# Input and mix blocks transposed by DMA instead of TensorE in the main part of a hybrid decoder layer

### Which function is being tuned?

```python
h = rmsnorm(x, norm_g[l])
proj = jnp.einsum('bsd,de->bse', h, w_in[l])          # 1024 -> 2816 columns
aq, ak, av, az, rq, rk, rv, rz = jnp.split(proj, cuts, axis=-1)
a = sliding_window_attention(aq, ak, av, att_sinks[l]) * silu(az)   # 8 heads, 2 KV heads, window 128
r = retention(rq, rk, rv, ret_gn_g[l]) * silu(rz)     # 4 heads, chunks of 128, state carried over chunks
mix = jnp.concatenate([a, r], axis=-1)                # (B, S, 1024)
x = x + jnp.einsum('bse,ed->bsd', mix, w_out[l])
return rmsnorm(x, final_g)
```

### What does the change do?

For main chunks from the third on (NPE = 2) the stage T issues one DMA transpose from hh to hT, SBUF to SBUF, in place of eight TensorE transposes and a copy; the first two main chunks and the prefix keep TensorE. M is a DMA transpose for all main chunks. T is asked for at the beginning of a step and M of a chunk ahead of the step's work; O moves from two to three steps behind its chunk, and the store becomes a stage of its own, one step behind O. In the list scheduler the new transfers carry costs of their own and a lead of 120 in place of 250.

```diff
@@ -24,11 +24,13 @@
 NEG = -30000.0
 ATT_SCALE = 64 ** -0.5
 SCHEDULE = True
+SP_LEAD, TR_LEAD = 250, 120
+NPE = 2
 DEFAULT_OPTS = dict(
     pools={"A": [0, 1, 2, 7], "B": [3, 4, 5, 6]},
-    order=[("load", -9, -4), ("tload", -3, -4), ("GF", 2, None), ("PV", None, 1),
-           ("OR", None, 1), ("KV", None, 1), ("O", None, 2), ("G", 1, None), ("R", None, 0), ("SC", None, 0),
-           ("T", -2, None), ("P", -1, -1), ("scT", None, 0), ("P2", -1, -1), ("M", None, 1), ("T", None, -2),
+    order=[("T", None, -1), ("load", -9, -3), ("tload", -3, -4), ("M", None, 2), ("store", None, 4), ("GF", 2, None),
+           ("PV", None, 1), ("OR", None, 1), ("KV", None, 1), ("O", None, 3), ("G", 1, None), ("R", None, 0), ("SC", None, 0),
+           ("T", -2, None), ("P", -1, -1), ("scT", None, 0), ("P2", -1, -1),
            ("GT", 1, None), ("front", -4, -3)],
     window=64,
     urgency=True,
@@ -183,6 +185,8 @@
                         c = max(0.058, n / 2160.0) + (0.024 if n == 256 else 0.0)
                     elif e == "sp":
                         c = 0.45
+                        if "sp" in op.cost:
+                            continue
                         out = kw["out"]
                         op.cost["dma"] = out.shape[0] * free_size(out) * 4 / 310e3
                     else:
@@ -211,6 +215,7 @@
         self.bin_us = bin_us
         self.bias = bias or {}
         self.bias_pre = bias_pre or {}
+        lead = {id(o): TR_LEAD if "sp" in o.cost else SP_LEAD for o in self.streams["sp"]}
         self.estimate_costs()
         allops = {}
         for st_ in self.streams.values():
@@ -224,7 +229,7 @@
         for o in reversed(allops):
             if o.eng == "sp":
                 sp_urg = min(sp_urg, o.urg)
-                o.urg = max(0, sp_urg - 250)
+                o.urg = max(0, sp_urg - lead[id(o)])
             for d in o.deps:
                 if o.urg < d.urg:
                     d.urg = o.urg
@@ -677,7 +681,14 @@
                          engines=(opts["hscale_main"] if is_main(c) else opts["hscale_pre"])),
               reads=[b_xs[sx], b_stat[st]], writes=[b_hh[hx(c)]])
 
+    def dma_tr(out, in_, b_out, b_in, q):
+        S.add("sp", lambda e: e.dma_start_transpose(out=out.rearrange("p (k t) -> p k t", k=8), in_=in_),
+              reads=[b_in], writes=[b_out], dmaq=q, cost={"sp": 1.25, "dma": 4.0})
+
     def st_T(c):
+        if c >= NP + NPE:
+            dma_tr(hT[c % 2][:], hh[hx(c)][:], b_hT[c % 2], b_hh[hx(c)], f"th{c % 2}")
+            return
         bank, bb = alloc("A")
         pb = bank.bitcast(BF16)
         for kb in range(8):
@@ -994,17 +1005,10 @@
 
     def st_M(c):
         s2 = c % 2
-        bank, bb = alloc("A")
-        pb = bank.bitcast(BF16)
-        for kb in range(8):
-            S.add("pe", lambda e, kb=kb: e.transpose(pb[:, kb * 128:(kb + 1) * 128],
-                                                     mix[s2][:, kb * 128:(kb + 1) * 128], ident_bf[:]),
-                  reads=[b_mix[s2], b_const], writes=[bb])
-        S.add(cp(mixT[s2][:], pb[:, 0:1024]), reads=[bb], writes=[b_mixT[s2]])
+        dma_tr(mixT[s2][:], mix[s2][:], b_mixT[s2], b_mix[s2], f"tm{s2}")
 
     def st_O(c):
         s2, sx = c % 2, c % NX
-        m = c - NP
         for half in range(2):
             bank, bb = alloc("A")
             for kb in range(8):
@@ -1027,6 +1031,9 @@
         S.add("dve", lambda e: e.scalar_tensor_tensor(out=yy[s2][:], in0=yy[s2][:], scalar=st[:, 2:3], in1=fg_rep[:],
                                                       op0=ALU.mult, op1=ALU.mult),
               reads=[b_yy[s2], b_stat2[s2], b_constB], writes=[b_yy[s2]])
+
+    def st_store(c):
+        s2, m = c % 2, c - NP
         S.add("sp", dma(out_d[m * CH:(m + 1) * CH, :], yy[s2][:]), reads=[b_yy[s2]], dmaq=f"st{s2}")
 
     def run_stage(name, c):
@@ -1077,10 +1084,12 @@
             st_M(c)
         elif name == "O":
             st_O(c)
+        elif name == "store":
+            st_store(c)
 
     order = opts["order"]
     t_first = min(o for n, o, m in order if o is not None)
-    for t in range(t_first, NT + 3):
+    for t in range(t_first, NT + 5):
         if t == t_first:
             load_wk(0)
             load_wk(1)
@@ -1099,13 +1108,9 @@
                     if t == min(c + 3, NP):
                         run_stage(name, c)
                 continue
-            if off_pre is not None and 0 <= t - off_pre < NP:
+            if off_pre is not None and 0 <= t - off_pre < NP + (NPE if name in ("load", "front", "T") else 0):
                 run_stage(name, t - off_pre)
-            if name == "load":
-                for c in range(NP, NT):
-                    if t == c + (off_pre if c - NX < NP else off):
-                        run_stage(name, c)
-            elif off is not None and t - off >= NP:
+            if off is not None and t - off >= NP + (NPE if name in ("load", "front", "T") else 0):
                 run_stage(name, t - off)
 
     if SCHEDULE:
```

More of the change, by code:

```diff
@@ L447, in build_program @@
     den, b_den = slots("den", 2, [128, 16], F32)
-    tmpa, b_tmpa = slots("tmpa", 1, [128, 512], F32)
     gns, b_gns = slots("gns", 2, [128, 12], F32)
@@ L483, in alloc_pair @@
         return ps_all[:, i * 512:(i + 2) * 512], [b_bank[i], b_bank[i + 1]]
-    qnames = ["pe", "act", "dve", "pool", "const", "constB", "cs0", "cs1", "dkt"]
+    qnames = ["pe", "act", "dve", "pool", "const", "constB", "cs0", "cs1", "dkt", "th0", "th1", "tm0", "tm1"]
     qnames += [f"ws{i}" for i in range(NST)]
```

### Where does the old version spend its time?

The page is one execution under the profiler, slowest core; times in us unless marked ns, Lnnn a source line. Parts: engine busy times, 40 slices in busy tenths (PEclk is TensorE's granted clock), DMA queues, the critical chain, the costliest instruction groups (busy, mean ns, idle before and its releaser), DMA issues.

```text
span 709.0 us, 17169 instructions; the slowest of 8 cores (705.6 to 709.0 us)
## 1 busy us (share of the span) xinstructions
PE 625.7 (88%) x5480; PEld 394.1 (56%) x5555; DVE 567.1 (80%) x1201; ACT 435.4 (61%) x767; POOL 196.2 (28%) x253
## 2 busy tenths in 40 slices
PE   0597786988999999999999999999999999999983
PEld 0464564555665565665655655656556655656641
DVE  0787787446888888888888888878889788888895
ACT  3777667644666666556665566666666666666652
POOL 3634242101222222222232222232222222322231
PEclk9998899999999999999999999999999999999998
DMA  7999979600112312202232131221203221200002
GB/s 234 320 334 328 300 210 321 218 16 1 61 45 89 108 33 98 93 3 99 83 118 75 38 114 67 85 76 49 101 32 120 76 76 63 89 31 31 31 32 89
DMA packets 23847, 77.76 MB, mean 110 GB/s; under 512 B 3152, under 2 KB 3536, under 8 KB 23760
## 3 DMA queue, kind: packets, MB, share of 16 engines
q1 hardware_dynamic: 23760, 76.67, 32.2%
HBM read 59.88 MB, written 16.78 MB: 108 GB/s over the span
## 4 chain that ended last, share of the span: by engine, by line
PE 76%; DVE 8%; issue 6%; DMA 4%; ACT 3%; POOL 1%; DVEq 0%; SPq 0%; POOLq 0%; ACTq 0%
PE ps L691 33%; PE ps L1011 14%; PE ps L697 10%; PE ps L684 4%; PE ps L854 3%; PE ps L931 3%; PE ps L887 2%; DMA wstage<-w_r 2%; PE ps L1000 2%; DVE gate L817 1%; DMA wstage<-w_o 1%; POOL stat L673 1%; PE ps L873 1%; PE ps L741 1%; PE ps L977 1%
## 5 line engine op out<-in xcount | busy, mean ns | idle before, releaser
L691 PE MATMUL ps<-Wa,hT 128*128 128x512 bf16 (+2 forms) x1000 | 168.1, 318 | 10.1 <-ACT hT L505 4.6
L691 PEld LDWEIGHTS ps<-Wa,hT 128*128 128x128 bf16 x1032 | 90.1, 101 | 66.7 <-issue 9.0
L1011 PE MATMUL ps<-Wo,mixT 128*128 128x512 bf16 x481 | 109.0, 379 | 11.5 <-DVE den L894 8.1
L691 PE MATMUL ps<-Wb,hT 128*128 128x512 bf16 x512 | 115.7, 379 | 0.0
L863 POOL TENSOR_SCALAR_AFFINE_SELECT PT<-PT 128x1024 bf16<-128x1024 bf16 x63 | 75.6, 1201 | 126.1 <-ACT PT L857 124.3
L987 POOL TENSOR_TENSOR gns<-gns,neghalf 128x4 f32<-128x4 f32 x32 | 33.7, 1052 | 205.3 <-DVE stat L670 114.4
L1011 PEld LDWEIGHTS ps<-Wo,mixT 128*128 128x128 bf16 x512 | 48.4, 98 | 65.1 <-issue 11.9
L691 PEld LDWEIGHTS ps<-Wb,hT 128*128 128x128 bf16 x512 | 48.8, 98 | 53.1
L857 ACT ACTIVATE PT<-ps,negC 128x1024 bf16<-128x1024 f32 x64 | 70.9, 1111 | 0.7 <-PE ps L697 0.2
L667 ACT ACTIVATE junk<-xs 128x1024 bf16<-128x1024 f32 x64 | 67.1, 1048 | 4.7 <-DMA xs<-x_all 3.4
L697 PEld LDWEIGHTS ps<-hT,Wb 128*128 128x128 bf16 x1024 | 61.2, 99 | 7.2 <-issue 0.7
(11 more groups left out here) (126 smaller groups left out, 1135.6 us busy)
## 6 DMA issues: line engine op xcount, KB each, us to landing
xs<-x_all SPq DMA_DIRECT2D x64, 512.0 KB, 8.4
out<-yy SPq DMA_DIRECT2D x32, 512.0 KB, 3.0
wstage<-w_r SPq DMA_DIRECT2D x16, 640.0 KB, 11.3
tb<-tabs SPq DMA_DIRECT2D x32, 256.0 KB, 4.4
wstage<-w_o SPq DMA_DIRECT2D x8, 512.0 KB, 8.5
wstage<-w_k SPq DMA_DIRECT2D x2, 512.0 KB, 6.7
gate<-cs_pre SPq DMA_DIRECT2D x2, 512.0 KB, 12.4
fg_rep_s<-fg_rep SPq DMA_DIRECT2D x1, 512.0 KB, 7.9
```

Of the source, the lines that this page charges most:

```text
L691: S.add("pe", lambda e, kb=kb: e.matmul(bank[:, c0:c0 + n], lhsT=hT[c % 2][:, kb * 128:(kb + 1) * 128], rhs=W[:, kb, w0:w0 + n], start=(kb ...
L1011: S.add("pe", lambda e, kb=kb, bank=bank, half=half: e.matmul(bank[:, 0:512], lhsT=mixT[s2][:, kb * 128:(kb + 1) * 128], rhs=Wo[:, kb, hal ...
```

### How fast was the old version?

| | |
|---|---|
| time, median of 3 runs | 709.88 us (709.41 to 710.18) |
| profiled execution, its own time | 710.5 us |
| span of the profiled core (all cores) | 709.0 us (705.6 to 709.0) |
| busy share PE / DVE / ACT / POOL | 88% / 80% / 61% / 28% |
| chain that ended last | PE 76%, DVE 8%, issue 6%, DMA 4%, ACT 3% |
| lines of the transposes in that chain | L684 4%, L1000 2% |
| mean granted TensorE clock, core 0 | 0.977 of full speed |

### What happened to the run time?

The kernel now needs 3.5% less time.

The changed kernel takes 0.9646 of the time before (95% interval 0.9621 to 0.9670): 684.0 and 685.7 us against a median of 710.03 us, about 25 us less. Two more of its runs (703.1 and 703.2 us) had two cores of one die at a granted clock of 0.93 and are left out of every comparison here, which is why the plain median of its four runs, 694.41 us, lies higher.

A forecast was written before the change was run, and what follows sets the result against it. TensorE was taken to set the pace in the main part, busy for 192.02 of 200 us and 276.23 of 290 us. The sum was 709.9 - 27 - 8 + 4 = 679 us, with a range of 668 to 700.

The forecast's parts named there:

- TensorE time for the transposes: Main chunks: 30 input and 32 mix blocks leave TensorE at 0.44 us each, 62 x 0.44 = 27 us less.
- the PSUM copies and the waits tied to them: 62 PSUM evacuations and two banks per chunk go, with most VectorE waits; 0.2 to 0.3 us a chunk, 8 us.
- a longer tail: End of kernel: the projection's later step and the last mix's landing add about 4 us.
- a chunk for 16.7 us: Main part before the change: six chunks in 100 us, TensorE computing about 15.9 us of each and idle 0.8.
- the TensorE waits ahead of the input's transposes: Input stage: TensorE's 0.85 us wait for a VectorE evacuation should mostly go, within the 8 us term.
- The branch on which the time ends on the other side: DMA queue: a transpose holding it 8 us or more sets the pace, about 800 us; chance of slower 0.16.
- the forecast's 9 us for both: DMA queue: both transposes of a chunk take 9 us beside 3.3 us already busy, fitting a 15.7 us chunk.

### Why was the prediction right, and which terms were mis-sized?

The forecast was 679 us, from 709.9 - 27 - 8 + 4: 27 us of TensorE time for the transposes, 8 us for the PSUM copies and the waits tied to them, 4 us of a longer tail. About 685 us were measured (ratio 0.9646).

**The main cause is as forecast: the kernel is faster because TensorE, busy for 96% of the main part, no longer spends 0.44 us on each of 62 blocks.** With the DMA transposes kept and 62 groups of idle transposes (of a constant, read by nobody) put back on TensorE, without any copies, the kernel took as long as before (ratio 1.0004, interval 0.9991 to 1.0017). In its main stretch the 60 groups that lie there cost 26.5 us of TensorE's busy time, 0.442 us each; the forecast had read 0.44 from the distance between two groups, not from the 0.61 us that the row shows as their length. The Trainium skill, "VectorE: DVE Perf Modes", section "Rules for kernel authors", advises TensorE for a 128x128 transpose when PSUM will do as its destination, and a DMA transpose otherwise. Here the blocks were wanted in SBUF and TensorE was the bound, and the trace agrees with the second choice, by 25 us.

**The terms, read from the traces of the kernel before and after.** On core 3, whose span fell by 25.6 us:

| term | forecast, us | measured, us |
|---|---|---|
| TensorE's time for the transposes | -27 | -24.6 |
| copies and the waits tied to them | -8 | -0.5 |
| tail | +4 | +4.4, of which 3.45 is a projection that left the main stretch |
| beginning of the first main chunk | none | -1.4 |

- TensorE's time: the main stretch has 28.1 us less of it, 3.45 of them the projection. At the full clock the 60 groups are worth 26.5 us (above); core 3 lost part of that again at the lower clock (last section).
- The waits: **this is the term that was mis-sized most.** Of the forecast's 8 us, 0.5 appeared as less idle time of TensorE in its main stretch (19.3 to 18.7 us). With the transposes by DMA and idle ones on TensorE, so without the copies, the idle time was 15.0 us (core 6). With the idle ones taken out too, TensorE came sooner to PSUM banks that VectorE had not yet read, and waited for 18.7 us. On cores with the full clock the stretch therefore fell by 22.8 us for 26.5 us less work.
- The tail: 29.1 us where there were 24.7, as forecast. Since 3.45 us of it are taken from the main stretch, the move itself costs only about 1 us.
- The beginning: not in the forecast, and less than the cores differ among themselves (134.3 to 140.1 us in the changed kernel).

So 679 us came near because the largest term was right, not because the 8 us were. The forecast also took a chunk for 16.7 us, 15.9 of them work and 0.8 waiting; 543.9 us for 31 chunks are 17.5 us, 16.9 of them work and 0.6 waiting. The sum does not rest on that, but there was less waiting to gain than it assumed.

Four kernels and their ratios give another split, on 709.9 us:

| step | ratio | us |
|---|---|---|
| order, leads and separate store, transposes still on TensorE | 1 to 1.0105 | +7.5 |
| transposes by DMA, TensorE does as many idle ones: no copies, no waits for their data | 1.0105 to 1.0004 | -7.2 |
| the idle transposes taken out (the change) | 1.0004 to 0.9646 | -25.4 |

Only the last step has its counterpart in the trace, the 26.5 us of TensorE's time. The list scheduler gave each of the four another order of work on VectorE and ScalarE, and such an order alone can cost more than the first two steps: with one number of its estimate altered the kernel took some 15 us longer. What of the 7.5 and the 7.2 us belongs to the step named and what to that order is not shown.

The forecast expected the TensorE waits ahead of the input's transposes to go, from one of 0.85 us that it had read. There were six of them in the main part, 3.9 us in all. They went and came back elsewhere. What TensorE waited for in the main part, core 3 (us in total, times, longest), before:

```profile
PE ps L1011 <- DVE den L894: 5.0, 10, 1.1
PE ps L854 <- DVE Sst L920: 4.5, 5, 1.5
PE ps L684 <- DVE gate L817: 3.9, 6, 1.0
```

and after:

```profile
PE ps L865 <- DVE Sst L931: 6.6, 8, 2.2
PE ps L865 <- DVE mix L913: 3.5, 3, 1.6
PE ps L865 <- DVE gg L1000: 2.6, 2, 1.3
```

L854 and L865 are the same score matmuls in the two kernels. The waits ahead of the input's transposes (L684) and the output projection (L1011) are gone, those ahead of the scores grew from about 5 to 12.7 us, and the idle time of the stretch stayed (19.3 and 18.7 us). With the state update's bank taken from the other pool the idle time fell to 13.7 us and the kernel took 681.05 us, which speaks for the banks as part of it, though VectorE's order was another one there too; the main stretch got 7.1 us shorter and the tail 3.8 us longer.

**The branch on which the time ends on the other side** was a transpose that holds the DMA queue for 8 us or more. It takes far less. The DMA share of a chunk went from 0.20 of 17.5 us to 0.43 of 16.5 us, so the two transposes of a chunk hold the DMA engines for 7.1 - 3.5 = 3.6 us, 1.8 us each, and they land in 3.1 to 3.3 us; the forecast's 9 us for both were bounded from plain transfers, which here take longer to land (8.5 us for 512 KB, 4.8 us for 256 KB). With every transpose doubled behind an unchanged order of work the share rose to 0.61 to 0.66 and the time was 686.24 us, the same within the intervals. The Trainium skill, "Advanced Engine Details and Errata", section "X-Bar Transpose (TRN2)", says that transposing DMAs are as fast as regular ones. This trace does not agree: the plain 1.31 MB of a chunk hold the engines for 3.5 us (374 GB/s), a transposed 0.26 MB for 1.8 us (146 GB/s). It costs nothing here, as the engines were idle.

**What stays open.** A first doubling, which the list scheduler knew of, took 861 us. The load is not its cause, by the run just told; TensorE waited there for VectorE, whose order of work had been rewritten (118 of 550 us), and the granted clock fell to 0.88. Telling the scheduler alone that a transpose takes 8 us instead of 4 gave 701 us, so that estimate explains some 15 of about 176 us; what makes the rest was not found. Nor is the tail fully explained: with the projection put back to two steps it was 29.9 us, no shorter, and TensorE then waited 4.0 us there for the last mix to land; that kernel took 692.98 us.

### What carries over to other kernels?

When one engine is busy for 96% of a stretch, work taken off it is worth nearly its time on it, read from the distance to the next group. What hangs on it (copies, banks) is worth less than it looks: a wait that disappears from one place is counted as gained only when the idle time of the whole stretch falls. Where a static scheduler orders the engines, nearly every edit also rewrites the order, and here that alone moved the time by some 15 us: add work behind the scheduler to see its load alone, and trust small differences between two schedules only where a trace shows the same time on the engine.

### What did the hardware show that was not expected?

The same wait had two outcomes. On core 3 and on core 0 of the changed kernel TensorE waited 2.21 us at the same place of its work, and only on core 3 did the granted clock fall to the lower of its two levels, 1.2 GHz in place of 2.4 (0.51 of full from 618.5 to 622.0 us, and 1.00 from 616.7 to 620.2 us on core 0): the 32 matmuls behind the wait took 3.58 us, on core 0 1.95 us. Timelines of TensorE, core 3 and then core 0:

```profile
618.32 0.40 PE L865 MATMUL ps<-aqT,kTa 128*128 128x512 bf16 x1 [2.21 <-DVE Sst L931]
618.54 3.58 PE L708 MATMUL ps<-hT,Wb 128*128 128x128 bf16 x32
```

```profile
616.49 0.38 PE L865 MATMUL ps<-aqT,kTa 128*128 128x512 bf16 x1 [2.21 <-DVE Sst L931]
616.71 1.95 PE L708 MATMUL ps<-hT,Wb 128*128 128x128 bf16 x32
```

Core 3 has three such places in its main stretch (at 161, 242 and 618 us; the waits ahead of the first two were 1.20 and 0.47 us, and 1.28 and 0.47 us), core 0 has none, with the same waits. They make 496.56 us of busy time in that stretch and 491.76 on core 0 for the same 4222 matmuls, 4.8 us on the core that sets the end; before the change core 3 had one such place, at 164 us.
